# Plain fp32 matmuls on raw weights in the last stage of a hybrid attention and mLSTM layer

## The chip, the cores and the metric

The kernel runs on all eight cores of one Trainium2 chip. Each core runs the same program on its own tokens; no core waits for another. The metric is the device time of the slowest core in microseconds, as the median of several executions. An execution that was profiled leaves a trace of every core; its views below are of core 6, the slowest, where nothing else is said.

## The reference, cut to what matters

One layer is computed for 128 context tokens and 1024 latent tokens with the same weights (D_MODEL 1024, D_FF 2816). The part that the change touches is what follows the two kinds of heads:

```python
    o = jnp.concatenate([o_att, o_ml.reshape(B, T, ML_WIDTH).astype(h.dtype)], axis=-1)
    return o @ w_out, ak, av, st_f, st_b
...
    x = x + g1 * out
    h = rmsnorm(x, norm2_g) * (1 + sc2) + sh2
    x = x + g2 * conv_ffn(h, w_up, conv_w, conv_b, w_down)
...
def conv_ffn(h, w_up, conv_w, conv_b, w_down):
    u = h @ w_up
    up = jnp.pad(u, ((0, 0), (1, 1), (0, 0)))
    u = up[:, :-2] * conv_w[0] + up[:, 1:-1] * conv_w[1] + up[:, 2:] * conv_w[2] + conv_b
    gate, val = jnp.split(u, 2, axis=-1)
    return (jax.nn.silu(gate) * val) @ w_down
```

Everything is fp32 at the interface.

## The kernel before, in words

Seven cores take 148 latent tokens each (two overlap with a neighbour, for the convolution), the eighth takes the context. A core keeps its activations transposed: a tile of 128 features by OWN = 148 tokens. The program has three stages, each a block of five engine programs that all engines leave together: `project` (adaLN, norm, input projection), `mix` (mLSTM, then 16 attention units) and `finish` (output projection, norm, up projection, convolution, gate, down projection).

**The weight stream.** All weights come in slices of 128 by 512 fp32 (256 KB), in the order of a list `STREAM`; SyncE issues one DMA for two slices. `load` waits until the pair that had held the same slots was used up. Before the change the ring `raw_slices` holds R = 12 slices and from the last stage on R_LATE = 18. A weight slice `i` has a number in the stream: output projection 16 slices (from OUT_AT), up projection 88 (from UP_AT), down projection 44 (from DOWN_AT).

**High and low parts.** A raw slice isn't multiplied as it is. It is rounded to the narrower type fp32r (`high`, line 235 on ScalarE or line 233 on VectorE), and the rest `raw - high` is taken into a second slice (`low`, line 242 on VectorE or GpSimd). The activations are split the same way: `h2` and `g` and `mix` each hold a high and a low part side by side, 2 x 148 columns. `pair` (lines 260 to 269) then makes two fp32r matmuls for each 128 x 128 block of weights: the high weights by both parts (296 columns, line 269) and the low weights by the high part (148 columns, line 266). The first 148 columns of a PSUM bank hold one sum and the next 148 another one, which have to be added. I call the work on one 128 x 128 block of weights a rank product, after the function `rank`. There are 4 in a slice, so 64 in the output projection, 352 in the up projection and 176 in the down projection.

**Who splits what.** In `mix` nine slices are split ahead (`PRE`), one in each attention unit from the tenth on: VectorE takes the high part between its other work, GpSimd the low part. In `finish` the lists `EARLY`, `next_slices` and `LATE` spread the splits over ScalarE, VectorE and GpSimd by `high_on_vector` and `low_on_pool`.

**One block of the up projection.** A block is 8 slices and makes four tiles of 148 columns, in one of two sets of PSUM banks. Then ScalarE copies the second sum out (`take_lows`, line 1643), VectorE adds the first (`add_lows`, line 1737) into an SBUF tile `fi_u`, ScalarE makes the centre tap from it (`centre`, line 1654), VectorE the two outer taps (`sides`, lines 1745 and 1750), ScalarE SiLU, VectorE the gate product (line 1758), ScalarE its high part and GpSimd its low part. TensorE may write the same banks again two blocks later, when `add_lows` has read them.

**The residuals.** `gated` (line 1685) adds the two sums of each tile to x in two steps. Between the output and the up projection lies the second norm: squares on ScalarE, their sum on TensorE (line 1579), the root on ScalarE, scale and shift on VectorE and ScalarE, with the high and low parts of `h2` (line 1716).

**What sets the order in `mix`.** SyncE issues in program order: the bias of attention unit n+3 as soon as unit n has released its buffer, and after every second bias one pair of raw slices. VectorE adds the bias (line 1387) in each unit.

Of the kernel before, what the change touches and what calls it, by code (L numbers as in the profile page):

```python
# [72 lines left out]
S, S_LATE = 9, 19  # L73
R, R_LATE = 12, 18
# [42 lines left out]
SPLIT_LATE = OUT_AT + S  # L117
RAW_LATE = (PLACE["w", SPLIT_LATE] + R) // 2 * 2


def slots(first, later, change, n):

    order = list(range(first, later)) + [(change + j) % first for j in range(first)]
    return [i % first if i < change else order[(i - change) % later] for i in range(n)]


SPLIT_SLOT = slots(S, S_LATE, SPLIT_LATE, SPLITS)
PAIR_SLOT = slots(R // 2, R_LATE // 2, RAW_LATE // 2, (len(STREAM) + 1) // 2)


# [13 lines left out]
def high_on_vector(i):  # L144
    return OUT_AT <= i < SPLIT_LATE or i >= SPLIT_LATE and i % 8 in (2, 6)


def low_on_pool(i):
    return OUT_AT <= i < SPLIT_LATE or i % 2 == 1 and (i >= OUT_AT or i < GATE_N + KT)

# [18 lines left out]
class Weights:  # L169


    def __init__(self, nc, ctx, io):
        self.io = io
        self.raw = ctx.enter_context(nc.sbuf_tensor("raw_slices", [P, R, BLK], F32))
        self.hi = ctx.enter_context(nc.sbuf_tensor("high_slices", [P, S, BLK], F32R))
        self.lo = ctx.enter_context(nc.sbuf_tensor("low_slices", [P, S, BLK], F32R))
        sem = lambda name: ctx.enter_context(nc.semaphore(name))
        self.raw_in = [sem(f"raw_in{j}") for j in range(R_LATE // 2)]
        self.mod_used, self.mod_taken = sem("mod_used"), sem("mod_taken")
        self.hi_act, self.hi_dve = sem("hi_act"), sem("hi_dve")  # L180
        self.lo_dve, self.lo_pool = sem("lo_dve"), sem("lo_pool")
        self.released = sem("released")
        self.loaded = 0

    def grow(self, nc, ctx):

        self.raw_more = ctx.enter_context(nc.sbuf_tensor("more_raw_slices", [P, R_LATE - R, BLK], F32))
        self.hi_more = ctx.enter_context(nc.sbuf_tensor("more_high_slices", [P, S_LATE - S, BLK], F32R))
        self.lo_more = ctx.enter_context(nc.sbuf_tensor("more_low_slices", [P, S_LATE - S, BLK], F32R))

    def raw_at(self, place, n=1):

        at = 2 * PAIR_SLOT[place // 2] + place % 2
        ring, at = (self.raw, at) if at < R else (self.raw_more, at - R)
        return ring[:, at:at + n, :] if n > 1 else ring[:, at, :]

    def parts(self, i, cols=slice(0, BLK)):

        at = SPLIT_SLOT[i]
        return (self.hi[:, at, cols], self.lo[:, at, cols]) if at < S else (self.hi_more[:, at - S, cols], self.lo_more[:, at - S, cols])  # L200

    def load(self, sp, until):

        while 2 * self.loaded < min(until, len(STREAM)):
            q = self.loaded
            before = 2 * q - (R if 2 * q < RAW_LATE else R_LATE)
            for e in STREAM[max(before, 0):max(before + 2, 0)]:
# [18 lines left out]
    def high(self, eng, i):  # L226

        raw = self.wait_raw(eng, ("w", i))
        before = i - (S if i < SPLIT_LATE else S_LATE)
        if before >= 0:  # L230
            eng.wait_ge(self.released, before + 1)
        if high_on_vector(i):
            eng.tensor_copy(self.parts(i)[0], raw).then_inc(self.hi_dve, 1)  # L233
        else:
            eng.activation(self.parts(i)[0], raw, ACT.Copy).then_inc(self.hi_act, 1)  # L235

    def low(self, eng, i):

        vec = high_on_vector(i)
# [1738 lines left out]
```

## Time and profile before

| | |
|---|---|
| time of 3 runs, median | 565.23 us (564.9 to 565.51) |
| profiled execution, span of the slowest core | 562.8 us |
| spans of the eight cores in it | 557.4 to 562.8 us |
| TensorE busy (matmuls) | 485.3 us, 86% |
| VectorE busy | 409.1 us, 73% |
| ScalarE busy | 238.0 us, 42% |
| GpSimd busy | 176.6 us, 31% |
| mean DMA traffic | 165 GB/s |

The profiled execution has no time of its own beside its span. The span runs from its first to its last instruction and is 2.4 us under the median of the runs, which also hold what lies around it. Busy matmul time overlaps itself, since matmuls are pipelined, so a busy TensorE isn't yet one at its limit. The shares are means over three stages with different limits.

### The profile page before, as it was taken

Reading aid. Unit: us, or ns where it says so; the run is one execution under the profiler, and the core shown is the slowest. Engines: PE = TensorE matmul, PEld = TensorE weight load, DVE = VectorE, ACT = ScalarE, POOL = GpSimd, SP = SyncE. Lnnn points to the kernel's source line nnn. Section 1 sums busy time; section 2 is a strip of 40 time slices with the busy share of each in tenths; the row PEclk is TensorE's granted clock in tenths of the full one; section 3 lists DMA queues with packets and bytes.
Section 4 is the critical chain, followed back from the end, with each engine's and each line's share of the span. In section 5 each row is a group of like instructions: output and inputs, shape, how many; then the busy total and the mean of one; then the engine's idle time right before and its main releaser. Section 6 shows DMA issues by size and latency. Waiting matters only on the chain. (4 is left out here: it accounts for less than half of the span.)

```text
span 562.8 us, 7961 instructions; the slowest of 8 cores (557.4 to 562.8 us)
## 1 busy us (share of the span) xinstructions
PE 485.3 (86%) x2881; PEld 407.6 (72%) x2881; DVE 409.1 (73%) x686; ACT 238.0 (42%) x456; POOL 176.6 (31%) x127
## 2 busy tenths in 40 slices
PE   0869899999999999999987667598988797878897
PEld 0224788888899888878855344597988797778896
DVE  2559796858998556019983444556999999999996
ACT  3644514420067525123243423335574655556620
POOL 0032230000010122033200022633756577577691
PEclk9979799999999999999998887687898999899999
DMA  7897577045669534013012323297366456556631
GB/s 236 297 298 246 164 219 249 0 151 179 209 188 319 190 127 152 22 65 101 3 71 83 114 84 114 84 295 273 113 222 212 166 191 215 194 159 221 223 110 45
DMA packets 26184, 92.90 MB, mean 165 GB/s; under 512 B 2836, under 2 KB 3732, under 8 KB 25632
## 3 DMA queue, kind: packets, MB, share of 16 engines
q1 hardware_dynamic: 25264, 90.41, 47.9%
q10 hardware_dynamic: 720, 1.45, 1.1%
q0 software_dynamic: 160, 0.52, 0.3%
q8 instruction: 23, 0.38, 0.3%
q14 instruction: 17, 0.14, 0.1%
HBM read 90.41 MB, written 1.96 MB: 164 GB/s over the span
## 5 line engine op out<-in xcount | busy, mean ns | idle before, releaser
L242 POOL TENSOR_TENSOR low_slices<-raw_slices,high_slices 128x512 fp32r<-128x512 f32 x31 | 50.7, 1648 | 119.1 <-DVE high_slices L233 74.4
L242 DVE TENSOR_TENSOR low_slices<-raw_slices,high_slices 128x512 fp32r<-128x512 f32 x72 | 53.3, 783 | 8.6 <-ACT high_slices L235 8.1
L242 POOL TENSOR_TENSOR more_low_slices<-raw_slices,more_high_slices 128x512 fp32r<-128x512 f32 x31 | 47.8, 1560 | 30.2 <-ACT more_high_slices L235 30.2
L235 ACT ACTIVATE high_slices<-raw_slices 128x512 fp32r<-128x512 f32 x85 | 49.7, 624 | 10.7 <-DMA raw_slices<-in_stream 5.3
L269 PE MATMUL fi_acc<-fi_h,high_slices 128*128 128x296 f32 x180 | 50.8, 366 | 1.8 <-DVE low_slices L242 1.8
L266 PE MATMUL fi_acc<-fi_h,low_slices 128*128 128x148 f32 x180 | 43.8, 248 | 9.1 <-DVE low_slices L242 9.1
L813 DVE SCALAR_TENSOR_TENSOR pj_mod_acc<-raw_slices,keep_csilu,pj_mod_acc 128x512 f32<-128x512 f32 x56 | 42.1, 751 | 11.3 <-DMA raw_slices<-in_stream 5.5
L269 PE MATMUL fi_acc<-fi_h,more_high_slices 128*128 128x296 f32 x172 | 48.0, 364 | 1.8 <-DVE more_low_slices L242 1.2
L266 PE MATMUL fi_acc<-fi_h,more_low_slices 128*128 128x148 f32 x172 | 41.6, 247 | 4.6 <-DVE more_low_slices L242 4.6
L266 PEld LDWEIGHTS fi_acc<-fi_h,low_slices 128*128 128x128 f32 x180 | 37.3, 209 | 10.2 <-DVE low_slices L242 10.2
L266 PEld LDWEIGHTS fi_acc<-fi_h,more_low_slices 128*128 128x128 f32 x172 | 35.5, 208 | 5.7 <-DVE more_low_slices L242 5.7
L1229 PE MATMUL mx_singles<-values,mx_kw 128*74 128x64 f32 x192 | 19.5, 265 | 22.4 <-ACT keep_heads L1311 19.4
L269 PEld LDWEIGHTS fi_acc<-fi_h,high_slices 128*128 128x128 f32 x180 | 36.9, 206 | 2.4 <-issue 2.4
L269 PEld LDWEIGHTS fi_acc<-fi_h,more_high_slices 128*128 128x128 f32 x172 | 34.9, 204 | 2.2 <-issue 2.2
L1229 PEld LDWEIGHTS mx_singles<-values,mx_kw 128*74 128x74 f32 x192 | 17.8, 179 | 24.0 <-ACT mx_kw L1305 22.1
L1745 DVE SCALAR_TENSOR_TENSOR fi_conv<-fi_u,keep_cols,fi_conv 128x147 f32<-128x147 f32 x44 | 35.0, 853 | 0.0
L1299 ACT ACTIVATE mx_prob<-mx_prob,mx_low 74x768 f32<-74x768 f32 x16 | 15.0, 935 | 44.0 <-DVE mx_low L1387 44.0
L1387 DVE CUSTOM_DVE_ANT_0 mx_prob<-mx_big,mx_bias 74x768 f32<-74x768 f32 x15 | 14.3, 951 | 23.1 <-issue 11.9
L242 DVE TENSOR_TENSOR more_low_slices<-raw_slices,more_high_slices 128x512 fp32r<-128x512 f32 x28 | 25.4, 930 | 7.4 <-DMA fi_x<-in_x_own 3.7
L242 POOL TENSOR_TENSOR low_slices<-more_raw_slices,high_slices 128x512 fp32r<-128x512 f32 x15 | 23.3, 1566 | 21.4 <-ACT high_slices L235 21.4
L235 ACT ACTIVATE more_high_slices<-raw_slices 128x512 fp32r<-128x512 f32 x45 | 25.4, 619 | 7.3 <-DMA raw_slices<-in_stream 7.3
L429 POOL DMA_DIRECT2D keysT<-in_cache_kT x1 | 1.0, 955 | 85.7 <-PE pj_unit L277 85.7
(314 smaller groups left out, 1408.2 us busy)
## 6 DMA issues: line engine op xcount, KB each, us to landing
raw_slices<-in_stream SPq DMA_DIRECT2D x129, 512.0 KB, 5.6
more_raw_slices<-in_stream SPq DMA_DIRECT2D x22, 512.0 KB, 5.0
tokens<-in_xT SPq DMA_DIRECT2D x4, 1024.0 KB, 12.8
mx_bias<-in_bias SPq DMA_DIRECT2D x16, 222.0 KB
fi_x<-in_x_own SPq DMA_DIRECT2D x1, 592.0 KB, 5.8
mx_state<-in_start SPq DMA_DIRECT2D x1, 516.0 KB, 3.9
out_new_state<-mx_state SPq DMA_DIRECT2D x1, 516.0 KB
out_new_v<-values SPq DMA_DIRECT2D x1, 512.0 KB
```

The lines of the kernel that those rows point to most:

```text
L235: eng.activation(self.parts(i)[0], raw, ACT.Copy).then_inc(self.hi_act, 1)
L242: eng.tensor_tensor(lo, self.raw_at(PLACE["w", i]), hi.bitcast(F32), ALU.subtract)\
L266: low = lambda: pe.matmul(out[:, 0:n], a[1], b[:, 0, :], start=False, stop=False)
L269: mm = pe.matmul(out, a[0], b, start=first, stop=last)
L429: pool.dma_start(kT[:, :, NEAR:], io["cache_kT"]).then_inc(context_in, 16)
L813: dve.scalar_tensor_tensor(out=to, in0=raw, scalar=csilu[:, k:k + 1], in1=to, op0=ALU.mult, op1=ALU.add).then_inc(w.mod_used, 1)
L1229: mm = pe.matmul(one[2 + n % 2][0:QT, 0:AD], probT[n % 2][:, t, :], v_at[:, t, h * AD:(h + 1) * AD], start=(t == 0), stop=(t == AT - 1))
L1299: act.activation(p, p, ACT.Exp, scale=-1.0, bias=low[0:QT, n:n + 1], accum_out=total[0:QT, n:n + 1]).then_inc(expd, 1)
L1387: dve.tensor_tensor_reduce(prob[n % 3][0:QT, :], score_bank(n), bias[n % 3][0:QT, :], -1.0, 3e38, ALU.add, ALU.min, low[0:QT, n:n + 1]).th ...
L1745: op = dve.scalar_tensor_tensor(out=to[:, c, 1:OWN], in0=x[:, c, 0:OWN - 1], scalar=cols[:, tap:tap + 1], in1=to[:, c, 1:OWN], op0=ALU.mul ...
```

## The change

Output, up and down projection read the raw slices: `rank` is one plain fp32 matmul of the 128 x 128 block of raw weights by 148 columns of fp32 activations. The high and low parts of these 148 slices and of `mix`, `h2` and `g` are gone, with all instructions that made them. The convolution reads the PSUM bank itself (`centre` and `sides` without `take_lows` and `add_lows`); TensorE may write a bank again when the convolution has read it (`conv_done`). `gated` has one step instead of two. The memory of the split parts goes to the ring: it has 12 slices in `project`, 32 from `mix` on and 68 in `finish`. In `mix`, SyncE issues ten pairs for the new slots right away, and the other eight pairs at the same places between the biases as before. GpSimd has no work in `finish`, and none in `mix` after its weighted keys.

```diff
-S, S_LATE = 9, 19
-R, R_LATE = 12, 18
+S = 9
+R, R_MIX, R_END = 12, 32, 68
...
+PAIRS = (len(STREAM) + 1) // 2
+GROW = ((0, R // 2), ((PLACE["m", MOD_BLOCKS - 2, 0] + R) // 2, R_MIX // 2), ((PLACE["w", OUT_AT] + R_MIX) // 2, R_END // 2))
...
-                if e[0] == "w":
+                if e[0] == "w" and e[1] < OUT_AT:
                     self.wait_low(sp, e[1])
+                elif e[0] == "w":
+                    sp.wait_ge(self.released, e[1] + 1)
...
-            ahead = PLACE["m", MOD_BLOCKS - 2, 0] + R
-            w.load(sp, ahead // 2 * 2)
+            w.load(sp, 2 * GROW[2][0] - 2 * KT)
...
-                w.load(sp, (ahead + sum(m < n for m in MOD_AT)) // 2 * 2)
-            w.load(sp, (ahead + 2 * KT) // 2 * 2)
+                w.load(sp, 2 * GROW[2][0] - 2 * KT + sum(m < n for m in MOD_AT) // 2 * 2)
+            w.load(sp, 2 * GROW[2][0])
...
-            w.pool(pool, PRE)
-
...
-                if PRE_FROM <= n < PRE_FROM + S:
-                    w.dve(dve, [PRE[n - PRE_FROM]])
...
-                at = slice(c * P, c * P + P)
-                return pair(pe, out[:, c, 0:2 * OWN], w.parts(i, at), x, first, last)
-
+                return pe.matmul(out[:, c, 0:OWN], w.raw_at(PLACE["w", i])[:, c * P:(c + 1) * P], x, start=first, stop=last)
...
-                if b >= 2:
-                    pe.wait_ge(u_done, b - 1)
+                else:
+                    pe.wait_ge(conv_done, 4 * (b - 1))
...
-                    w.wait_low(pe, i)
+                    w.wait_raw(pe, ("w", i))
...
-                    act.activation(conv[b % 2][:, c, :], u[b % 2][:, c, :], ACT.Identity, scale=cols[:, tap:tap + 1], bias=cols[:, off:off + 1])\
+                    act.activation(conv[b % 2][:, c, :], banks[b % 2][:, c, 0:OWN], ACT.Identity, scale=cols[:, tap:tap + 1], bias=cols[:, off:off + 1])\
...
-                to, x = conv[b % 2], u[b % 2]
+                to, x = conv[b % 2], banks[b % 2]
...
-                dve.tensor_tensor(gx[b % 2][:, :, :], conv[b % 2][:, 0:2, :], conv[b % 2][:, 2:4, :], ALU.mult).then_inc(g_done, 1)
+                dve.tensor_tensor(g[:, 2 * b:2 * b + 2, :], conv[b % 2][:, 0:2, :], conv[b % 2][:, 2:4, :], ALU.mult).then_inc(g_done, 1)
```

Three places show how the rows of an engine move. Line numbers of the changed kernel are its own. First VectorE over one block of the up projection, before: `fi_u`, `fi_gx` and `fi_conv` are the tiles named above, `raw_in` the landing of a raw pair, `hi_act` a high part from ScalarE.

```order
L1737 TENSOR_TENSOR fi_u<-fi_acc,fi_lows 128x592 [waits fi_conv_done,fi_lows_read]
L1758 TENSOR_TENSOR fi_gx<-fi_conv 128x296 [waits fi_g_lo,fi_conv_done,fi_silu_done]
L233 CAST more_high_slices<-raw_slices 128x512 [waits released,raw_in1]
L242 TENSOR_TENSOR more_low_slices<-raw_slices,more_high_slices 128x512 [waits hi_dve]
L242 TENSOR_TENSOR more_low_slices<-raw_slices,more_high_slices 128x512 [waits hi_act]
L1745 SCALAR_TENSOR_TENSOR fi_conv<-fi_u,keep_cols,fi_conv 128x147 [waits fi_centred] x4
L1750 SCALAR_TENSOR_TENSOR fi_conv<-fi_u,keep_cols,fi_conv 128x147 [waits fi_vec_link]
L1750 SCALAR_TENSOR_TENSOR fi_conv<-fi_u,keep_cols,fi_conv 128x147 x3
L233 CAST more_high_slices<-more_raw_slices 128x512 [waits released,raw_in6]
L242 TENSOR_TENSOR more_low_slices<-more_raw_slices,more_high_slices 128x512 [waits hi_dve]
L242 TENSOR_TENSOR more_low_slices<-more_raw_slices,more_high_slices 128x512 [waits hi_act]
```

The same engine over two blocks of the changed kernel:

```order
L1647 SCALAR_TENSOR_TENSOR fi_conv<-fi_acc,keep_cols,fi_conv 128x147 [waits fi_centred] x4
L1652 SCALAR_TENSOR_TENSOR fi_conv<-fi_acc,keep_cols,fi_conv 128x147 [waits fi_vec_link]
L1652 SCALAR_TENSOR_TENSOR fi_conv<-fi_acc,keep_cols,fi_conv 128x147 x3
L1658 TENSOR_TENSOR fi_g<-fi_conv 128x296 [waits fi_conv_done,fi_silu_done]
L1647 SCALAR_TENSOR_TENSOR fi_conv<-fi_acc,keep_cols,fi_conv 128x147 [waits fi_centred] x4
L1652 SCALAR_TENSOR_TENSOR fi_conv<-fi_acc,keep_cols,fi_conv 128x147 [waits fi_vec_link]
L1652 SCALAR_TENSOR_TENSOR fi_conv<-fi_acc,keep_cols,fi_conv 128x147 x3
L1658 TENSOR_TENSOR fi_g<-fi_conv 128x296 [waits fi_conv_done,fi_silu_done]
```

The two casts, the four differences and the sum into `fi_u` are gone; the eight taps and the gate product stay, in the same order.

Second TensorE at the head of `finish`, before (`keep_mix` holds the heads' output, `lo_pool` is a low part from GpSimd):

```order
L1555 MATMUL fi_acc<-keep_mats,keep_heads 128x74 x8
L269 MATMUL fi_acc<-keep_mix,high_slices 128x296 [waits lo_pool]
L266 MATMUL fi_acc<-keep_mix,low_slices 128x148
L269 MATMUL fi_acc<-keep_mix,high_slices 128x296
L266 MATMUL fi_acc<-keep_mix,low_slices 128x148
L269 MATMUL fi_acc<-keep_mix,high_slices 128x296
```

And in the changed kernel:

```order
L1501 MATMUL fi_acc<-keep_mats,keep_heads 128x74 x8
L1497 MATMUL fi_acc<-keep_mix,more_raw_slices 128x148 [waits raw_in8]
L1497 MATMUL fi_acc<-keep_mix,more_raw_slices 128x148 x3
L1497 MATMUL fi_acc<-keep_mix,more_raw_slices 128x148 [waits raw_in8]
L1497 MATMUL fi_acc<-keep_mix,more_raw_slices 128x148 x3
L1497 MATMUL fi_acc<-keep_mix,more_raw_slices 128x148 [waits raw_in9]
L1497 MATMUL fi_acc<-keep_mix,more_raw_slices 128x148 x3
```

Two matmuls of a rank product became one, and the wait for a split became one for the landing of the raw pair.

Third VectorE in the last attention units of `mix`, before. A unit adds its bias (`mx_prob`), and the row behind it reads the accumulated minimum; `keep_o_gate` gathers the last modulation block:

```order
L1387 ISA mx_prob,mx_low<-mx_big,mx_bias 74x768 [waits mx_turned_p,mx_bias_in2,mx_scored]
L1387 ISA mx_low 74x1
L1379 RECIPROCAL mx_total<-mx_total 74x1 [waits mx_expd]
L1405 SCALAR_TENSOR_TENSOR keep_o_gate<-raw_slices,keep_csilu,keep_o_gate 128x512 [waits mod_used,raw_in3]
L233 CAST high_slices<-raw_slices 128x512 [waits released,raw_in1]
L1387 ISA mx_prob,mx_low<-mx_big,mx_bias 74x768 [waits mx_turned_p,mx_bias_in0,mx_scored]
```

And in the changed kernel:

```order
L1374 ISA mx_prob,mx_low<-mx_big,mx_bias 74x768 [waits mx_turned_p,mx_bias_in2,mx_scored]
L1374 ISA mx_low 74x1
L1366 RECIPROCAL mx_total<-mx_total 74x1 [waits mx_expd]
L1392 SCALAR_TENSOR_TENSOR keep_o_gate<-more_raw_slices,keep_csilu,keep_o_gate 128x512 [waits mod_used,raw_in6]
L1374 ISA mx_prob,mx_low<-mx_big,mx_bias 74x768 [waits mx_turned_p,mx_bias_in0,mx_scored]
```

The cast that stood ahead of the next unit's bias, with its wait for a raw pair, is gone.

## Rows read from the trace of the kernel before

**Rows 1.** The head of the page: the span.

```profile
span 562.8 us, 7961 instructions; the slowest of 8 cores (557.4 to 562.8 us)
```

**Rows 2.** Windows: stretch, length, busy us PE PEld DVE ACT POOL, PEclk, DMA share, GB/s.

```profile
400.00:450.00 50.00, 42.62 (x318) 41.18 (x318) 49.51 (x70) 28.26 (x58) 33.41 (x24) 0.96 0.60 201
```

**Rows 3.** Timeline of VectorE, one up block: start, us, engine, line, operation [idle before].

```profile
428.24 0.77 DVE L1737 TENSOR_TENSOR fi_u<-fi_acc,fi_lows 128x592 f32<-128x592 f32 x1
...
429.72 1.49 DVE L233 CAST more_high_slices<-raw_slices 128x512 fp32r<-128x512 f32 x1
...
432.95 3.27 DVE L1745 SCALAR_TENSOR_TENSOR fi_conv<-fi_u,keep_cols,fi_conv 128x147 f32<-128x147 f32 x4
436.26 1.22 DVE L1750 SCALAR_TENSOR_TENSOR fi_conv<-fi_u,keep_cols,fi_conv 128x147 f32<-128x147 f32 x4
...
439.06 0.77 DVE L1737 TENSOR_TENSOR fi_u<-fi_acc,fi_lows 128x592 f32<-128x592 f32 x1
```

**Rows 4.** Timeline of TensorE in the output projection: its first high matmul and two later ones.

```profile
365.05 0.60 PE L269 MATMUL fi_acc<-keep_mix,high_slices 128*128 128x296 f32 x1
...
371.21 0.34 PE L269 MATMUL fi_acc<-keep_mix,high_slices 128*128 128x296 f32 x1
...
374.67 0.35 PE L269 MATMUL fi_acc<-keep_mix,high_slices 128*128 128x296 f32 x1
```

**Rows 5.** Timeline of TensorE in the mLSTM: plain fp32 matmuls of 148 columns.

```profile
264.81 0.41 PE L1184 MATMUL mx_big<-mx_qw,mx_state 128*128 128x148 f32 x2
265.06 0.67 PE L1183 MATMUL mx_big<-mx_pw,keep_ones 128*128 128x148 f32 x4
...
265.81 1.73 PE L1160 MATMUL mx_singles<-tokens,mx_kw 128*128 128x129 f32 x14
```

**Rows 6.** Windows of core 6: the mLSTM, the output projection, the up projection.

```profile
247.00:283.00 36.00, 35.57 (x234) 28.61 (x235) 29.46 (x64) 11.56 (x27) 13.55 (x8) 1.00 0.21 66
...
364.00:384.00 20.00, 19.84 (x138) 19.88 (x139) 10.48 (x23) 9.80 (x20) 8.20 (x6) 0.83 0.85 273
...
400.00:520.00 120.00, 101.62 (x737) 98.11 (x737) 118.85 (x171) 69.15 (x144) 81.03 (x57) 0.94 0.59 198
```

**Rows 7.** Timelines of VectorE, GpSimd, ScalarE and TensorE at the end of mix.

```profile
343.13 0.95 DVE L1387 CUSTOM_DVE_ANT_0 mx_prob<-mx_big,mx_bias 74x768 f32<-74x768 f32 x1
...
347.55 0.95 DVE L1387 CUSTOM_DVE_ANT_0 mx_prob<-mx_big,mx_bias 74x768 f32<-74x768 f32 x1 [1.57 <-issue]
...
353.54 0.43 DVE L233 CAST high_slices<-raw_slices 128x512 fp32r<-128x512 f32 x1 [4.30 <-DMA raw_slices<-in_stream]
353.88 0.95 DVE L1387 CUSTOM_DVE_ANT_0 mx_prob<-mx_big,mx_bias 74x768 f32<-74x768 f32 x1
...
356.80 7.01 POOL L242 TENSOR_TENSOR low_slices<-raw_slices,high_slices 128x512 fp32r<-128x512 f32 x4 [0.96 <-DVE high_slices L233]
...
361.64 0.31 ACT L1311 ACTIVATE keep_heads<-mx_singles,mx_total 74x64 f32<-74x64 f32 x1 [0.64 <-PE mx_singles L1229]
...
364.16 1.15 PE L1555 MATMUL fi_acc<-keep_mats,keep_heads 74*128 74x74 f32 x8 [2.55 <-PEq L1022]
```

**Rows 8.** Timelines of TensorE and VectorE between output and up projection.

```profile
383.60 0.34 PE L269 MATMUL fi_acc<-keep_mix,more_high_slices 128*128 128x296 f32 x1
...
384.49 1.64 DVE L242 TENSOR_TENSOR low_slices<-more_raw_slices,high_slices 128x512 fp32r<-128x512 f32 x1
...
386.05 1.45 DVE L1685 SCALAR_TENSOR_TENSOR fi_x<-fi_acc,keep_mod,fi_x 128x148 f32<-128x148 f32 x4
...
391.61 0.37 DVE L1716 SCALAR_TENSOR_TENSOR fi_h<-fi_y,keep_mod,fi_h 128x148 fp32r<-128x148 f32 x1 [0.20 <-ACT fi_h L1635]
...
392.39 0.58 PE L269 MATMUL fi_acc<-fi_h,more_high_slices 128*128 128x296 f32 x1 [0.60 <-DVE fi_h L1719]
```

**Rows 9.** Timeline of TensorE: the first and the last high matmul of the down projection.

```profile
509.32 0.30 PE L269 MATMUL fi_acc<-fi_g,more_high_slices 128*128 128x296 f32 x1
...
559.61 0.34 PE L269 MATMUL fi_acc<-fi_g,more_high_slices 128*128 128x296 f32 x1
```

More of the change, by code:

```diff
@@ L114, with pair_slots @@
 DOWN_AT = UP_AT + UP_BLOCKS * KT
[L117 to L128, printed above, removed]
+PAIRS = (len(STREAM) + 1) // 2
+GROW = ((0, R // 2), ((PLACE["m", MOD_BLOCKS - 2, 0] + R) // 2, R_MIX // 2), ((PLACE["w", OUT_AT] + R_MIX) // 2, R_END // 2))
+def pair_slots():
+    slot, before, fresh, oldest, made = [], [], [], [], 0
+    for q in range(PAIRS):
+        for at, n in GROW:
+            if q == at:
+                fresh.extend(range(made, n))
+                made = n
+        before.append(None if fresh else oldest.pop(0))
+        slot.append(fresh.pop(0) if fresh else slot[before[q]])
+        oldest.append(q)
+    return slot, before
+PAIR_SLOT, PAIR_BEFORE = pair_slots()
 def mod_at(part, k):
@@ L180, in __init__, with grow @@
[L180 to L189, printed above, removed]
+    def grow(self, nc, ctx, name, first, end):
+        self.rings.append((first, ctx.enter_context(nc.sbuf_tensor(name, [P, end - first, BLK], F32))))
@@ L1500, in finish @@
         U = UP_BLOCKS
-        HALF = KT // 2
         def out_slices(b):
@@ L1678, in _ @@
             link = Links(dve, vec_link)
-            def gated(out, tiles, acc, gate, done, x):
-                for part in range(2):
-                    for j in tiles:
-                        m = mod_at(gate, j)
-                        op = dve.scalar_tensor_tensor(out=out[:, j, :], in0=acc[:, j % 4, part * OWN:(part + 1) * OWN], scalar=modc[:, m:m + 1],
-                                                      in1=(out if part else x)[:, j, :], op0=ALU.mult, op1=ALU.add)
-                        if part:
-                            op.then_inc(done, 1)
-                    if not part:
-                        link.wait(op)
@@ L1692, in gated_by_columns, with gated @@
-            def gated_by_columns(out, acc, gate, done, x, cols_done, end, beside=lambda k: None):
+            def gated(out, j, acc, gate, done, x):
+                m = mod_at(gate, j)
+                dve.scalar_tensor_tensor(out=out[:, j, :], in0=acc[:, j % 4, 0:OWN], scalar=modc[:, m:m + 1], in1=x[:, j, :],
+                                         op0=ALU.mult, op1=ALU.add).then_inc(done, 1)
+            def gated_by_columns(out, acc, gate, done, x, cols_done, end):
                 for c in range(4):
```

233 lines of the change are left out of this document (76 added, 157 removed).

## The prediction

> **What bounds the kernel now.** I read the page first. The span is 562.8 us [rows 1], and the 565.23 us median of the runs is 2.4 us more. I make the sum against the span and add those 2.4 us at the end. The change touches the last stage and the end of the one before it, so I went on to the windows of the busy time by stage. In a stretch of the up projection VectorE works 49.51 of 50 us, TensorE 42.62 [rows 2]. The reader is to see that the stage which looks like a matmul stage is paced by VectorE.
>
> The timeline of VectorE in one block tells with what. From one `fi_u` sum to the next it takes 439.06 - 428.24 = 10.82 us [rows 3]. From the cast at 429.72 us to the taps at 432.95 it splits slices, 3.2 us, and again from the end of the taps (436.26 + 1.22) to the next sum, 1.6 us; the sum itself takes 0.77, the taps 3.27 and 1.22 us. TensorE would need less: in the output projection 14 pairs of matmuls start between 371.21 and 374.67 us [rows 4], which is 0.247 us for a rank product, so 32 of them make 7.9 us. So 2.9 us per block are lost to VectorE.
>
> **What the plain matmul costs.** The trace has the very shape, 128 x 128 weights by 148 fp32 columns, in the mLSTM. Each matmul stands there as two records. Eight records, four matmuls, start between 264.81 and 265.81 us [rows 5] (the row left out is another matmul like the first): 0.25 us each, with new weights for every one. Upper bound: the next row keeps its own end, 1.73 us for seven matmuls of 129 columns, which scaled by 148/129 is 0.284 us. Lower bound: the pair's 0.247. I take 0.25, since that row has the shape itself. So TensorE gains nothing from the change by itself, and loses nothing: 592 rank products are 146 us as pairs and 148 us as plain matmuls. What the change gives is that nobody makes TensorE wait.
>
> **The sum, place by place.**
>
> *End of `mix`.* VectorE's cast waits 4.30 us for its raw pair, and the last unit's bias at 353.88 us starts right behind it [rows 7]. The pair is queued behind that unit's bias load, so the bias itself had landed earlier. Between two units with no pair between their biases I see 347.55 - 343.13 = 4.42 us; by that spacing the last one could start at 352.0, 1.9 us earlier. Lower bound: only the cast's own 0.34 us. I take 1.5, nearer the upper end, because the cast is shown waiting for nothing but that pair. All that follows in the unit hangs on that bias: exp, transposes, values, the last head on ScalarE, which ends at 361.95. GpSimd ends later still, 356.80 + 7.01 = 363.81, and `finish` begins at 364.16. That tail goes too: 1.9 us. Together 3.4 us, bounds 2.2 and 3.8. The ten early pairs that SyncE now issues at the head of `mix` lie where DMA moves 66 GB/s [rows 6] and nobody waits for one; the other eight stand where they stood, so the biases come no later.
>
> *Output projection.* TensorE is slow up to about 371.2 us and then at its higher level [rows 4]: some 13 pairs in 6.16 us. A plain matmul at the lower level (1.2 instead of 2.4 GHz) costs twice 0.25; 12 of them fill the same 6.2 us, and 52 follow at 0.25: 19.2 us instead of 383.94 - 365.05 = 18.9. Loss 0.3 us.
>
> *Between the projections.* 8.45 us pass from the last matmul (383.60 + 0.34) to the up projection at 392.39. VectorE spends 1.64 us on a difference ahead of the last residuals, and these take two steps per tile, ending at 387.50 [rows 8]. Now the last tile needs one step, 0.36 us, 0.5 with its wait. From there to 392.39 are 4.9 us, of which the low part of `h2` (0.37 us and its wait) goes: 4.5. So 5.0 us instead of 8.45: 3.45 less.
>
> *Up projection.* Before: 509.32 - 392.39 = 116.9 us [rows 8, 9]. Now: I let TensorE start slow for the same 6.2 us (12 rank products) and do 340 at 0.25: 91.2 us. Gain 25.7 us. Is there another wait behind the one removed? TensorE needs a bank again when the convolution of two blocks ago is through. Per block VectorE has four taps (3.27 us now, beside GpSimd), four more (1.22 us) and the gate. Whether the first four fall to the price of the second four or stay, the eight taps take 2.4 to 4.5 us, with the gate at most 5.5, and TensorE works 8.0 us on the next block meanwhile. Both bounds cost nothing.
>
> *Down projection.* Before 559.95 - 509.32 = 50.6 us [rows 9], now 176 x 0.25 = 44.0. Gain 6.6 us. The gate products of the last block are needed only for the 21st of its 22 inputs, 20 us in.
>
> *The tail.* The last tile is added in one step instead of two: 0.4 us.
>
> Sum: -3.4 + 0.3 - 3.45 - 25.7 - 6.6 - 0.4 = -39.3 us. Span 523.5, time **526 us**. The bounds: 0.247 instead of 0.25 for 568 matmuls is -1.7 us, 0.284 is +19 us; the end of `mix` +-1; no slow start of the up projection -3.1.
>
> **Can the slices come fast enough?** A slice is 262 KB, and TensorE takes one per 1.0 us, 262 GB/s. The output projection's window moved 273 GB/s, the up projection's 198, there held back by the splits [rows 6]. At the start 32 slices lie ready and 36 more have free slots; from 363 us (the stage's start at 360.8 and 2 us for x) to the up projection at 385.9 come 24 more, 16 are used up, and the DMA is 40 slices ahead. At 273 GB/s it is never caught. At 198 GB/s the last of the other 116 slices lands at 363 + 116 x 1.32 = 516 us, some 2 us after its turn; only below 160 GB/s would the whole gain be gone.
>
> **The rivals.**
>
> *The clock does not hold (8 in 100).* The long stretch of plain matmuls, on all cores at once, runs below the full clock. Against it: the mLSTM is made of such matmuls without a gap, and its 36 us were granted 1.00 [rows 6], the higher level. For it: 36 us aren't 150, and the up projection now was granted 0.94. If a fifth of the 130 us of TensorE work after the first slow start were at the lower level, that would add about 26 us: 552. The Trainium skill has a rule of this kind: "TensorE: Matmul & The Clock Gate", Part 1, says that once three cores of a die run dense matmuls a current limit takes the die to 13/16 of the clock. By that 0.25 would become 0.308 us, an estimate by the page, and the sum some 33 us more: 559. The 1.00 of 36 us on this core doesn't bear it out.
>
> *Matmuls near the upper price, or small waits for pairs (7 in 100).* The weights of a rank product come out of a slice that was just written, the mLSTM's lay there longer; 0.26 to 0.284 us gives 531 to 545.
>
> *Slower (3 in 100).* TensorE, no longer waiting for parts in SBUF but pair by pair for DMA, falls into short gaps and stays at the lower level, as it does between the attention units, for most of the stage. At 0.5 us per rank product everything takes some 140 us longer, 666. It decides from 79 us at the lower level on, a good half of the stage, since each costs half a microsecond. Against it stands the lead of 40 slices.
>
> *The change doesn't do what it says (2 in 100).* VectorE waits somewhere else, such as for `conv_done`, and a block stays near 10.8 us: then only the ends change, and 552 to 558 results.
>
> **How the numbers follow.** 80 in 100 for the forecast, its own range 518 to 531. To hold 8 in 10 with the price of the matmul open I go from 517 to 542. A measurement of this kernel can tell about 0.2% (1.1 us) from no change. Faster: the forecast, the second rival, nearly all of the first and the last, 0.95. Same 0.01, slower 0.04.
>
> **What would show it.** Right: one group of 1184 records of 128x148 in the last stage at about 0.125 us from start to start; the up projection a band of TensorE without idle time that waits for VectorE; VectorE under half busy there; GpSimd idle; the granted clock at 1.00 but for the two slow starts; the last unit's bias not preceded by a wait for a raw pair. Wrong: TensorE idle in front of matmuls with a raw pair as the releaser; a granted clock under 0.95 from 400 us on; matmuls 0.14 us apart at full clock; or `finish` no earlier than 362 us.

## The result, and the profile after

The changed kernel takes 552.41 us (median of four executions: 551.87, 552.41, 552.42 and 572.42), the kernel before 565.37 on the same chip: a ratio of 0.976, with an interval of 0.974 to 0.978. It is faster by 13 us, where 39 were forecast; 552.4 lies outside the range of 517 to 542. The ratio leaves out the last two, in which one die was held further down than the other (in the last one cores 2 and 3 had a mean clock of 0.85 to 0.86; why, stays open).

The head of the page, with the busy time and share of the span of each engine (x instructions), answers [rows 1].

```profile
span 550.6 us, 7399 instructions; the slowest of 8 cores (544.2 to 550.6 us)
...
PE 499.3 (91%) x2881; PEld 424.0 (77%) x2881; DVE 267.9 (49%) x536; ACT 170.9 (31%) x328; POOL 42.4 (8%) x37
```

The profiled execution took 552.41 us, 1.8 more than its span. The windows of the slowest core, number 2, answer [rows 2, 6]; the columns are the same.

```profile
368.00:373.00 5.00, 5.00 (x42) 5.00 (x41) 0.00 (x0) 0.00 (x0) 0.00 (x0) 1.00 0.99 294
372.00:374.00 2.00, 2.00 (x18) 2.00 (x17) 0.08 (x1) 0.00 (x0) 0.00 (x0) 0.99 0.96 264
376.00:382.00 6.00, 6.00 (x42) 6.00 (x41) 1.11 (x3) 1.78 (x4) 0.00 (x0) 0.81 0.99 307
400.00:450.00 50.00, 50.00 (x331) 50.00 (x331) 15.99 (x46) 12.20 (x29) 0.00 (x0) 0.81 0.94 306
500.00:530.00 30.00, 30.00 (x200) 30.00 (x199) 2.67 (x9) 0.45 (x1) 0.00 (x0) 0.81 0.03 11
532.00:535.00 3.00, 3.00 (x24) 3.00 (x23) 0.00 (x0) 0.00 (x0) 0.00 (x0) 0.92 0.00 0
535.00:548.00 13.00, 13.00 (x105) 12.91 (x103) 1.11 (x3) 0.00 (x0) 0.00 (x0) 1.00 0.05 18
```

Two things stand here. First, TensorE is busy for 50.00 of 50 us where it had 42.62, and VectorE for 15.99 where it had 49.51 [rows 2]: the stage is now paced by TensorE, as forecast. Second, the column PEclk. In the output projection, at 368 us, it is 1.00. From 374 us it is 0.81, and but for a few microseconds at 0.50 behind the second norm it stays there through the up projection and most of the down projection; from 533 us it is 1.00 again. 0.81 is neither of the two levels that the kernel before shows. What it does to the price is read from the records, two for each rank product: 331 in 50 us make 0.302 us, 105 in 13 us make 0.248. The second is the 0.25 of the prediction.

The timeline of VectorE answers [rows 3]: one block of the up projection (start, length, and in brackets the idle time before it with its releaser).

```profile
440.00 1.47 DVE L1647 SCALAR_TENSOR_TENSOR fi_conv<-fi_acc,keep_cols,fi_conv 128x147 f32<-128x147 f32 x4 [6.44 <-ACT fi_conv L1589]
441.50 1.20 DVE L1652 SCALAR_TENSOR_TENSOR fi_conv<-fi_acc,keep_cols,fi_conv 128x147 f32<-128x147 f32 x4
442.81 0.47 DVE L1658 TENSOR_TENSOR fi_g<-fi_conv 128x296 f32<-128x296 f32 x1
449.71 1.47 DVE L1647 SCALAR_TENSOR_TENSOR fi_conv<-fi_acc,keep_cols,fi_conv 128x147 f32<-128x147 f32 x4 [6.44 <-ACT fi_conv L1589]
```

A block takes 9.71 us, VectorE works 3.3 of them and waits 6.44 for ScalarE, which waits for TensorE. It takes the taps straight from PSUM (`fi_acc`), at 1.47 us for the first four; they had been 3.27.

The timeline of TensorE over the last stage answers [rows 4, 8, 9].

```profile
364.45 19.05 PE L1497 MATMUL fi_acc<-keep_mix,more_raw_slices 128*128 128x148 f32 x128
...
389.31 3.00 PE L1497 MATMUL fi_acc<-fi_h,raw_slices 128*128 128x148 f32 x14 [1.37 <-DVE fi_h L1629]
...
497.57 2.75 PE L1497 MATMUL fi_acc<-fi_g,last_raw_slices 128*128 128x148 f32 x17
...
535.89 12.24 PE L1497 MATMUL fi_acc<-fi_g,more_raw_slices 128*128 128x148 f32 x96
```

From 389.31 us to the end of the last row, 548.13, no row has idle time in front of it. The up projection takes 497.57 - 389.31 = 108.3 us (before 116.9, forecast 91.2), the down projection 50.6 (before 50.6, forecast 44.0).

At the head of the attention the change shows a wait that was not there. SyncE's queue on core 2:

```profile
257.98 15.04 SPq L220 DMA_DIRECT2D more_raw_slices<-in_stream  x10
...
282.66 16.84 SPq L1109 DMA_DIRECT2D mx_bias<-in_bias  x5
```

And VectorE there, the biases of the third and the fourth unit:

```profile
288.29 0.95 DVE L1374 CUSTOM_DVE_ANT_0 mx_prob<-mx_big,mx_bias 74x768 f32<-74x768 f32 x1
...
293.71 0.95 DVE L1374 CUSTOM_DVE_ANT_0 mx_prob<-mx_big,mx_bias 74x768 f32<-74x768 f32 x1 [4.01 <-PE mx_big L1195]
```

The fourth unit starts 5.42 us after the third. The same core of the kernel before:

```profile
289.86 0.95 DVE L1387 CUSTOM_DVE_ANT_0 mx_prob<-mx_big,mx_bias 74x768 f32<-74x768 f32 x1
...
291.19 0.95 DVE L1387 CUSTOM_DVE_ANT_0 mx_prob<-mx_big,mx_bias 74x768 f32<-74x768 f32 x1
```

There it was 1.33 us. The row names TensorE as the releaser, but its scores for that unit had ended at 289.2 us; the experiments below show that it was the bias.

### The profile page after: what moved, and what is told of

Same layout as the page of the kernel before. It is cut to its first block and busy times, and to the rows that moved or that the text cites. A ratio compares the mean times of both kernels' runs of the same rounds, so it can differ in the third digit from the quotient of the medians.

```text
span 550.6 us, 7399 instructions; the slowest of 8 cores (544.2 to 550.6 us)
## 1 busy us (share of the span) xinstructions
PE 499.3 (91%) x2881; PEld 424.0 (77%) x2881; DVE 267.9 (49%) x536; ACT 170.9 (31%) x328; POOL 42.4 (8%) x37
## 5 line engine op out<-in xcount | busy, mean ns | idle before, releaser
L1497 PE MATMUL fi_acc<-fi_h,last_raw_slices 128*128 128x148 f32 x320 | 48.9, 326 | 0.0
L1497 PEld LDWEIGHTS fi_acc<-fi_h,last_raw_slices 128*128 128x128 f32 x320 | 48.7, 223 | 0.0
L1497 PE MATMUL fi_acc<-fi_g,last_raw_slices 128*128 128x148 f32 x256 | 38.5, 323 | 0.0
L1497 PEld LDWEIGHTS fi_acc<-fi_g,last_raw_slices 128*128 128x128 f32 x256 | 38.4, 220 | 0.0
L1497 PE MATMUL fi_acc<-fi_h,raw_slices 128*128 128x148 f32 x192 | 30.9, 335 | 1.4 <-DVE fi_h L1629 1.4
L1497 PEld LDWEIGHTS fi_acc<-fi_h,raw_slices 128*128 128x128 f32 x192 | 30.6, 231 | 1.4 <-issue 1.4
L1497 PE MATMUL fi_acc<-fi_h,more_raw_slices 128*128 128x148 f32 x192 | 29.7, 326 | 0.0
L1497 PEld LDWEIGHTS fi_acc<-fi_h,more_raw_slices 128*128 128x128 f32 x192 | 29.4, 222 | 0.0
L269 PE MATMUL pj_two<-high_slices,pj_h_near 128*128 128x512 f32 x56 | 22.0, 392 | 1.3 <-DVE low_slices L244 1.2
L269 PE MATMUL pj_rows<-high_slices,pj_h_near 128*128 128x512 f32 x56 | 22.4, 400 | 0.0
```

The source lines that it names most:

```text
L269: pe.matmul(out, a[0], b[0], start=first, stop=False)
L1497: return pe.matmul(out[:, c, 0:OWN], w.raw_at(PLACE["w", i])[:, c * P:(c + 1) * P], x, start=first, stop=last)
```

## The experiments

Two theories stood at the start. **A**: the 0.81 is a limit that depends on what the matmuls switch, so on their data. **B**: it comes from the transfers, or from a TensorE that is busy for so long, whatever it multiplies. A third (**C**): the matmul on fresh weights is slow by itself.

### Data taken away, on all cores and on some

One edit in the layout of the inputs makes a core "dead": its matmuls run on real weights, at the same times and behind the same transfers, but multiply zeros. `LIVE` lists the others: none in the first run, then (0, 1, 4, 6), (0, 1, 2, 4, 5, 6) and (0, 1, 2, 3).

```
+LIVE = ()
...
+        if core not in LIVE:
+            per_core[-1] |= {n: np.zeros_like(per_core[-1][n]) for n in ("xT", "x_own", "cols", "cache_kT", "cache_v", "start")}
```

No core live:

> All eight cores get zeros in place of x, the modulation and gain columns, the cached keys and values and the start states, so every rank product of the last stage multiplies real weights by zeros; program, transfers and waits are those of the changed kernel, and the results are left out. Theory A (a limit that depends on what the matmuls switch: dense plain fp32 products of random data on many cores at once bring the granted clock to 0.81): no stretch at 0.81, a rank product at 0.25 us, up and down projection together about 135 us, time 522 to 528 us. Rival B (the transfers of 270 to 350 GB/s together with a busy TensorE, or a busy TensorE alone for so long, bring it): 0.81 from about 374 us on as in the changed kernel, time 550 to 554 us. Rival C (a plain matmul on freshly written weights is slow by itself): granted clock 1.00, yet 0.30 us a rank product and 550 us.

It took 525.56 us (524.70 to 526.91), 0.926 of the kernel before (0.923 to 0.930). The windows of its slowest core:

```profile
400.00:450.00 50.00, 50.00 (x400) 50.00 (x399) 19.27 (x55) 12.14 (x30) 0.00 (x0) 1.00 1.00 329
450.00:500.00 50.00, 50.00 (x400) 50.00 (x399) 13.31 (x39) 8.09 (x20) 0.00 (x0) 1.00 0.19 66
```

The granted clock is 1.00, 400 records in 50 us are 0.25 us a rank product, and TensorE and the DMA are as full as in the changed kernel. B and C fall. The timeline of TensorE on that core:

```profile
363.39 17.79 PE L1497 MATMUL fi_acc<-keep_mix,more_raw_slices 128*128 128x148 f32 x128
...
386.58 5.68 PE L1497 MATMUL fi_acc<-fi_h,raw_slices 128*128 128x148 f32 x30 [1.70 <-DVE fi_h L1629]
...
476.91 5.32 PE L1497 MATMUL fi_acc<-fi_g,last_raw_slices 128*128 128x148 f32 x41
...
509.12 12.24 PE L1497 MATMUL fi_acc<-fi_g,more_raw_slices 128*128 128x148 f32 x96
```

The up projection takes 90.3 us (forecast 91.2), the down projection 44.4 (44.0). That the whole comes within half a microsecond of the forecast 526.0 is partly luck: the stage's start is 1.6 us later than forecast, and the output projection 1.4 shorter.

Two cores live on each die, on one die neighbours, on the other not:

> Only cores 0, 1, 4 and 6 work on real data, two on each die (zeros on the other four, whose results are left out). Theory A with the rule of the Trainium skill, page TensorE: Matmul & The Clock Gate, Part 1 (a third core of a die trips it, two never do): no core at 0.81, time about 524 us. Rival D (the limit is each core's own): cores 0, 1, 4 and 6 at 0.81 and 548 to 551 us, the other four near 520 us at 1.00. Rival B: all at 0.81.

552.91 us. Span and mean granted clock of each core:

```profile
core 0: 547.0 us, clock 0.904
core 1: 550.6 us, clock 0.899
core 2: 524.2 us, clock 0.954
core 3: 521.3 us, clock 0.961
core 4: 523.0 us, clock 0.951
core 5: 526.4 us, clock 0.955
core 6: 522.3 us, clock 0.954
core 7: 525.4 us, clock 0.948
```

Neither of the theories had this. Cores 0 and 1 are caught, their dead neighbours on the die are not, and 4 and 6, just as live, go free. So neither the core nor the die is the unit, but a pair of neighbours: 0 and 1, 2 and 3, and so on. In one of the four executions all of cores 4 to 7 were low as well (542 to 552 us); why, stays open.

Three cores live on each die:

> Cores 0, 1, 2, 4, 5 and 6 work on real data, three on each die; 3 and 7 on zeros, results left out there. Theory A with the die as its unit and three cores enough: all eight cores at 0.81, the idle-data cores 3 and 7 too, time about 550 us. If more load than that is wanted: 1.00 everywhere and 524 us. Rival D: cores 3 and 7 alone at 1.00 and near 520 us.

551.54 us; cores 0, 1, 4 and 5 at 0.90 to 0.91, cores 2 and 6, live beside a dead neighbour, at 0.96 and through after 517.1 and 522.0 us. In two of its three executions the pair 4 and 5 went free. The pair is the unit; whether it is caught is partly chance.

One die live:

> Cores 0 to 3 work on real data, 4 to 7 on zeros, results left out there. Theory A with the die as its unit: cores 0 to 3 at 0.81 and 548 to 551 us, cores 4 to 7 at 1.00 and 517 to 524 us. If the whole chip is the unit: either all at 0.81 or none. Rival B: all eight at 0.81.

552.86 us: cores 0 to 3 at 0.91 and 545.3 to 547.3 us, cores 4 to 7 at 0.95 to 0.96 and 519.2 to 522.0, in the profiled execution. As theory A has it, with two pairs caught at once. In another of the four, which took 572.46 us, cores 0 and 1 were at 0.85 to 0.86; that too stays open.

The records of the granted clock show the pair as well. In every trace here the two cores of a pair fall to 0.81 within 0.3 us of each other, and the pairs of one execution at different times: in the changed kernel 0 and 1 at 372.6 and 372.4 us, 2 and 3 at 373.9 and 374.1, 4 and 5 at 394.8 and 395.0, 6 and 7 at 367.2 and 367.5.

### How long it lasts

> The changed kernel, but from the sixth block of the up projection on every rank product multiplies its weights by a tile of zeros (those sums and the output are left out); up to there real data, so that the limit is tripped as before at about 374 us, and the load that tripped it ends at about 428 us. Theory H (once tripped, a pair of cores stays at 0.81 for about 160 us whatever it runs): 0.81 until about 533 us, time 549 to 553 us as the changed kernel. Rival L (it holds as long as the load): back to 1.00 soon after 428 us, time 530 to 536 us.

```
-                        mm = rank(banks[b % 2], i, c, h2[:, k, :], k == 0, k == KT - 1)
+                        mm = rank(banks[b % 2], i, c, h2[:, k, :] if b < 5 else none[:, :], k == 0, k == KT - 1)
...
-                        mm = rank(banks[(U + d) % 2], i, c, g[:, f, :], f == 0, f == FT - 1)
+                        mm = rank(banks[(U + d) % 2], i, c, none[:, :], f == 0, f == FT - 1)
```

`none` is a tile of zeros; the last eight slices take it too. 552.72 us. On core 0, which is caught at 365.8 us, the products are of zeros from 435.9 us on (428 was expected; on core 6, not caught, it is 424.6). TensorE's first row of them, and two windows:

```profile
435.90 14.74 PE L1498 MATMUL fi_acc<-fi_none,last_raw_slices 128*128 128x148 f32 x96
...
430.00:530.00 100.00, 100.00 (x661) 100.00 (x661) 23.38 (x68) 14.16 (x35) 0.00 (x0) 0.81 0.31 96
536.00:545.00 9.00, 8.67 (x69) 8.45 (x68) 1.40 (x4) 0.00 (x0) 0.00 (x0) 1.00 0.07 27
```

And of core 6, which was not caught in this execution:

```profile
430.00:500.00 70.00, 70.00 (x559) 70.00 (x558) 20.04 (x58) 12.12 (x30) 0.00 (x0) 1.00 0.37 126
```

Theory H holds: the load that trips the limit may go, and 0.81 stays, here until 529.4 us, 94 us more. That makes 164 us from the fall to the rise. It is no property of this run: in all traces together 24 cores rose again before their kernel ended, and each did so 159 to 164 us behind its fall (the time at 0.50 behind the second norm counted in), with the load on or gone. The other 14 caught cores ended at 0.81, 146 to 154 us behind their fall. All 38 fell either 4 to 11 us behind the first matmul of the output projection or, 32 to 37 us behind it, in the up projection; in the traces no pair that got past both was caught later. So a few microseconds of load cost nearly the rest of the stage.

> The changed kernel with 40 more plain fp32 matmuls of 148 columns on random data (keys by queries, written where nobody reads) on every core at the end of the mLSTM, some 10 us at about 285 us. All results kept. Theory H (once caught, a pair of cores stays at 0.81 for about 160 us whatever it runs, as the records of all the runs so far last 159 to 163 us): 0.81 from about 290 to about 450 us, where the attention hides most of it, then 1.00 over the rest of the up and the down projection: 535 to 547 us. Rival L (the limit holds as long as the load does): back to 1.00 in the attention, caught again in the output projection, and the extra matmuls come on top: 556 to 562 us. Rival N (these products don't trip it): as L, without an early spell.

```
             read_out(N - 1)
+            for j in range(40):
+                pe.matmul(one[2][:, 0:OWN], k_own[:, j % MH, j // MH % 2, :], q_ml[:, (j + j // 8) % MH, :], start=True, stop=True)
```

It was meant to trip the limit early, so that it would run out in the attention. Rival N came in, at 555.29 us (554.93 to 555.35, just under its 556): the 40 matmuls ran without a gap and without effect, and the limit came later, as in the changed kernel. The windows of core 6:

```profile
283.00:294.00 11.00, 11.00 (x88) 10.90 (x87) 5.01 (x10) 2.28 (x5) 0.00 (x0) 1.00 0.16 53
...
400.00:450.00 50.00, 50.00 (x332) 50.00 (x331) 15.71 (x45) 11.40 (x26) 0.00 (x0) 0.81 0.93 308
```

So a stretch of such matmuls that is granted 1.00 doesn't clear another stage. Nor is it the length: on this core the fall came 4.4 us behind the first matmul of the output projection.

### What trips it: form and gaps

> The kernel before, but from the third block of the up projection on no slice is split any more: every rank product there takes its high and low parts from the sixteen slices of the first two blocks, in pairs of fp32r matmuls as before, with the raw slices still loaded and waited for (so most products of the last stage are of other weights, their sums left out). TensorE then has pairs without waits for splits, on real random data, with as many busy columns as the changed kernel. Theory A1 (the plain fp32 matmul draws more than the pair): no stretch at 0.81, a rank product 0.25 us, an up block about 8 us, down 44 us, time 528 to 538 us. Theory A2 (any gapless matmul stage on random data in this shape brings the limit, the kernel before escaped it by its waits): 0.81 from the dense stretch on, time 550 to 560 us.

```
+def fixed(i):
+
+    return UP_AT + (i - UP_AT) % (2 * KT) if i >= FIXED_AT else i
...
-                return pair(pe, out[:, c, 0:2 * OWN], w.parts(i, at), x, first, last)
+                return pair(pe, out[:, c, 0:2 * OWN], w.parts(fixed(i), at), x, first, last)
```

532.3 us in the profiled execution, in which no pair of cores was caught: TensorE busy 50.00 of 50 us at a granted clock of 1.00, 407 records. In the three others one pair was caught, and they took 551.4 to 552.0. I count by the mean granted clock of the two cores, under 0.92 against over 0.94: 3 of 16 pairs, where the changed kernel has 14 of 16 over its four executions. Pairs of fp32r matmuls can trip the limit too, but rarely; A1 and A2 are each half right. The kernel before, in the same call on the same chip, had 4 of 12 pairs of cores under 0.92, and 14 of 124 over all calls; no trace of it caught one of these, so at what level they ran isn't shown. So its waits may not keep it free either.

> The kernel before with one slice in four of the up and down projection left whole: its rank products are plain fp32 matmuls on the raw slice, the other three are split and multiplied in pairs; ScalarE now makes all the high parts there, VectorE two low parts a block instead of four and no cast. All results kept. From the rows of before a block costs VectorE 0.77 + 0.87 + 4.5 + 2 x 0.85 = 7.8 us, TensorE 8.0, so about 8.2 us instead of 10.8. Theory A1 (what trips the limit is the draw of plain fp32 products; pairs stay about at its edge): no stretch at 0.81 on most cores, 533 to 542 us where no neighbouring pair of cores is caught, some 20 us more where one is. Theory A2 (a stage without gaps is enough, or a quarter of plain products is): 0.81 on most cores, 552 to 562 us.

```
+def plain(i):
+    return UP_AT <= i < DOWN_AT and (i - UP_AT) % 4 == 2 or i >= DOWN_AT and (i - DOWN_AT) % FT % 4 == 2
...
+                if plain(i):
+                    return pe.matmul(out[:, c, 0:OWN], w.raw_at(PLACE["w", i])[:, at], x, start=first, stop=last)
                 return pair(pe, out[:, c, 0:2 * OWN], w.parts(i, at), x, first, last)
```

538.45 us, 0.951 of the kernel before (0.949 to 0.953), so faster than both. One pair in sixteen was caught. VectorE still sets the pace (28.08 of 30 us busy, TensorE 27.34): a block takes 9.04 us, not 8.2, because the eight taps cost 6.0 to 6.4 us here (3.8 to 4.3 for the first four, 2.1 for the others), where the expectation had 4.5.

> As the kernel with a quarter of plain slices, but with every other slice of the up and down projection plain. All results kept. VectorE and GpSimd have less to split, so TensorE sets the pace: blocks of 8.1 to 8.5 us instead of 9.04. If plain products trip the limit by their share: between the quarter (one pair of cores in sixteen caught) and the whole (nearly all): about 528 to 534 us where none is caught, some 550 us in many of the runs. If only the whole stage in plain products trips it: 528 to 534 us in most runs.

```
+PLAIN_UP, PLAIN_DOWN = (1, 2), (2, 3)
...
+def plain(i):
+    return UP_AT <= i < DOWN_AT and (i - UP_AT) % 4 in PLAIN_UP or i >= DOWN_AT and (i - DOWN_AT) % FT % 4 in PLAIN_DOWN
```

Two executions without a caught pair took 528.38 and 529.45 us, two with cores 0 and 1 caught 548.66 and 549.81; the median is 539.06, before 567.22. The first two are faster than any other kernel here on real data, and even the others are under the changed kernel's 552.4. Windows of its slowest core in the profiled execution:

```profile
400.00:450.00 50.00, 50.00 (x403) 50.00 (x402) 41.65 (x74) 33.57 (x69) 21.10 (x16) 1.00 0.84 265
450.00:500.00 50.00, 50.00 (x404) 50.00 (x402) 38.22 (x64) 28.74 (x60) 24.85 (x18) 1.00 0.81 260
```

TensorE is as full as in the changed kernel, on real data, at 1.00. Two pairs of sixteen were caught; on the same chip the kernel with the late zeros had 13 of 16.

> The changed kernel with a pause of TensorE ahead of every fourth slice of the first output block and of the up and down projection (it waits for a small GpSimd instruction, some 0.7 us each time, 37 of them), so that TensorE works in plain products about as much of the time as in the kernel with a quarter of them, nine tenths. All results kept. If the share of busy time decides: no stretch at 0.81 on most cores, 545 to 553 us from 524 plus the pauses. If the plain form decides: 0.81 as in the changed kernel and the pauses on top, 565 to 580 us.

```
+        REST = [i for i in [*range(OUT_AT, OUT_AT + KT), *range(UP_AT, SPLITS - KT)] if i % 4 == 2]
...
+                if i in REST and c == 0:
+                    pe.wait_ge(rested, REST.index(i) + 1)
```

The pauses were longer than meant (TensorE busy 83.8 of 100 us on core 2). One execution had no caught pair and took 561.22 us, the other had two and took 579.78: 2 of 8 pairs. So gaps help as well, and cost more than they bring. Plain products in every slice and no gap: that is the combination that is caught most often. Whether the transfers have a part in it stays open: alone they don't trip the limit, as the zeros show, but all 38 falls came with the DMA engines over half busy (0.52 and more in the 5 us before), and no run takes the transfers away from this stage on real data.

### The wait at the head of the attention

> The changed kernel, but SyncE issues the ten raw pairs that it had put at the head of mix, and the eight after them, one per attention unit behind that unit's bias. All results kept. Theory Q (the bias of the fourth unit lies behind these ten pairs in the queue: it starts 5.4 us after the third one's instead of 1.3 before): the fourth unit follows within 2 us, finish begins 2.5 to 4 us earlier than in the changed kernel on every core, time 548.5 to 550.5 us. Rival (what the units lose is TensorE's low clock level between its bursts, not the bias): finish where it was, 552 us; or slower, if a pair now delays each bias: 553 to 556.

```
-            w.load(sp, 2 * GROW[2][0] - 2 * KT)
             sp.wait_ge(state_done, N)
...
-                w.load(sp, 2 * GROW[2][0] - 2 * KT + sum(m < n for m in MOD_AT) // 2 * 2)
+                w.load(sp, 2 * GROW[1][0] + 2 * (n + 1))
```

The fourth unit did follow sooner (3.3 us after the third on core 2), but the kernel took 565.38 us (before 566.06 in the same call). A unit now took 6.3 us by the median, where the changed kernel has 5.1 on the average, and `finish` began at 375.70 us on that core: a pair issued behind one bias delays the next one. The rival was right that spreading costs; it is the same cause as in theory Q, spread out.

> The changed kernel, but SyncE issues only two raw pairs at the head of mix and none between the biases of the attention; the other sixteen follow behind the last bias. All results kept. Theory Q2 (each raw pair queued ahead of a bias costs the attention time: the ten at the head some 4 us at the fourth unit, the eight between the biases some 1.8 us each where they lie on the path): units 4.4 to 4.6 us apart throughout, finish begins at 354 to 358 us instead of 362 to 364, time 544 to 547 us while cores are held at 0.81, no stall of the output projection, since it takes a slice a microsecond and gets one in 0.8 us. Rival (TensorE's lower level in the attention sets the units): finish at 361 to 364 us, 550 to 553 us. Rival (the pairs are then missing): the output projection waits for raw pairs, 553 us or more.

```
-            w.load(sp, 2 * GROW[2][0] - 2 * KT)
+            w.load(sp, 2 * GROW[1][0] + 4)
...
-                w.load(sp, 2 * GROW[2][0] - 2 * KT + sum(m < n for m in MOD_AT) // 2 * 2)
```

The third to the fifth unit of core 2:

```profile
285.68 0.95 DVE L1373 CUSTOM_DVE_ANT_0 mx_prob<-mx_big,mx_bias 74x768 f32<-74x768 f32 x1
...
287.11 0.95 DVE L1373 CUSTOM_DVE_ANT_0 mx_prob<-mx_big,mx_bias 74x768 f32<-74x768 f32 x1
...
291.68 0.95 DVE L1373 CUSTOM_DVE_ANT_0 mx_prob<-mx_big,mx_bias 74x768 f32<-74x768 f32 x1 [1.43 <-DMA mx_bias<-in_bias]
```

The fourth unit is back at 1.43 us behind the third, and the others at 4.5 to 4.7, but for the last two (6.9 each, where the late pairs begin). `finish` begins at 355.4 to 360.9 us, by the median of the cores 357.6, against 362.1 in the changed kernel, and the output projection waits for no slice. The time is 549.52 us (548.24 to 550.42, and one execution at 564.95), some 3 us better than 552.4 and not the 5 to 8 expected: the cores that were caught in the profiled execution were caught later, at 393 to 394 us, and all four were still at 0.81 at the end.

## Why the prediction missed

*VectorE as the pace, the waits removed, the slices in time:* right. TensorE has no idle time from 389.31 us on, no raw pair is waited for there, and the DMA has moved everything by 480 us.

*The price of a rank product:* 0.25 us held where the clock is 1.00 (0.248 at the end of the changed kernel, 0.25 in the kernel with zeros). The step that failed is the sentence with which the rival **The clock does not hold** was set aside: "Against it: the mLSTM is made of such matmuls without a gap, and its 36 us were granted 1.00". With it 0.25 us was kept for the whole of the up and the down projection, where the records at 0.81 show 0.302. Those 36 us were true and were no evidence for the last stage: the 40 gapless matmuls of the early load ran at 1.00 as well, and later in the same execution the same core was at 0.81. What the last stage has that the mLSTM lacks stays open; in the changed kernel the mLSTM, TensorE busy for 36.00 of 36 us beside 205 GB/s on core 2, was granted 1.00 too. That rival, with 8 in 100, should have had far more of the chance; its 552 is the time that was measured, though by another clock, a fifth of the work at the lower level, which is not what the trace shows.

The Trainium skill, "TensorE: Matmul & The Clock Gate", Part 1, says that a current limit takes a die to 13/16 of the clock once three of its cores run dense matmuls, and that all-zero operands do not trip it. The traces agree with the size, 0.81, and with the zeros, 1.00. The Trainium skill says in the same place that one or two busy cores never trip it and that the whole die is taken; here two neighbours on real data were enough (cores 0 and 1 at 0.90), and the other cores of the die, on zeros, stayed at 0.95 to 0.96. The Trainium skill says there, too, that the limit holds while the load lasts; with the late zeros core 0 stayed at 0.81 for 94 us behind its last product of real data, and the changed kernel came back to 1.00 under full load. In both the measurement decides.

Two of the signs that the prediction had named for being wrong came: a granted clock under 0.95 from 400 us on, and, by the median of the cores, `finish` no earlier than 362 us.

*The sum, place by place,* on core 2 against the forecast span of 523.5 us. `finish` begins 2.7 us later than forecast (363.44 for 360.8), the output projection 0.1 later after that; it takes 19.05 us for 19.2, which is luck (TensorE reached 1.00 earlier than forecast and fell to 0.81 from 374 us on; with zeros it took 17.79); between the projections 5.8 for 5.0; the up projection 108.3 for 91.2; the down projection 50.6 for 44.0; the tail 2.5 as forecast. 2.7 + 0.1 - 0.15 + 0.8 + 17.1 + 6.6 = 27.1, which is 550.6 - 523.5. So 23.7 of the 27.1 are the clock in the up and the down projection.

*The end of `mix`,* forecast at -3.4, bounds 2.2 and 3.8: by the median over the cores `finish` begins at 362.1 us, before at 362.3. GpSimd's tail is gone: from the last bias to `finish` it is 363.44 - 354.47 = 9.0 us on core 2, before 10.3 on the core of [rows 7]. The cast's wait is gone too, but the last two units together take 11.2 us (before 10.8); what holds the last but one now was not tried. And 4.1 us went at the fourth unit. The sentence that failed is that the ten early pairs lie "where DMA moves 66 GB/s and nobody waits for one": the biases stand behind them in the same queue. Without those pairs and the eight after them `finish` begins 4.5 us earlier.

*Between the projections,* forecast at -3.45: 5.8 instead of 8.45, so -2.65. The direction was right, the size off by 0.8.

*The rivals:* matmuls near the upper price (0.26 to 0.284) did not show at 1.00; TensorE at half its clock with gaps for DMA did not show; the change did what it says.

## What to carry to other kernels

When a change makes TensorE gapless on several cores at once, price its matmuls at the lowest clock that such a stage has shown, not at that of a short busy stretch of the kernel before, and look at the granted clock of every core afterwards. A kernel with the same busy time can escape the limit by its form: here a stage half in pairs of fp32r matmuls ran at 1.00 on 14 of 16 pairs of cores and was faster than the one all in plain fp32, though the slowest core decides, and two of its four executions had a caught pair. And a transfer that is moved "where nobody waits" is first to be looked up in its queue: what stands behind it there waits.

## What the runs showed of the hardware

- A granted clock of 0.81 of 2.4 GHz, a third value beside those of the kernel before, on pairs of neighbouring cores: with cores 0, 1, 4 and 6 on real data, 0 and 1 were at 0.90 to 0.91 over the span in four of four executions, and the rest at 0.95 to 0.97 in three of them.
- It depends on the data: with zeros as the moving operand, gapless plain fp32 matmuls of the same count and times stayed at 1.00 over 120 us, with the transfers at up to 329 GB/s, and none of 16 pairs of cores was caught.
- It outlasts its cause and ends under load: 0.81 until 529.4 us on a core whose products were all of zeros from 435.9 us on, then 1.00 at the same load. In the changed kernel, too, core 2 came back to 1.00 at 533.3 us with TensorE busy without a gap. From fall to rise it was 159 to 164 us on all 24 cores that rose before their end.
- A busy TensorE alone doesn't bring it: in the changed kernel the input projection, fp32r matmuls of 512 columns on all eight cores, was busy for 119.9 of 120 us (120 to 240 us) at 1.00.
- Pairs of cores caught, of those run on real data in the whole stage: 14 of 16 in plain fp32 (13 and 14 of 20 and 14 of 24 in the variants with late pairs, early load and spread pairs), 2 of 8 in plain fp32 with pauses, 2 of 16 half in plain fp32, 1 of 16 with a quarter, 3 of 16 in pairs without gaps.
- A raw pair of 512 KB issued behind each bias of 222 KB, in one queue, makes an attention unit 6.3 us long by the median; without any pair between the biases it is 4.5 to 4.7.
